# Routed experts on one core: the token and gate lists summed in bf16 in place of f32

## What was changed

The one-hot tile and `tg` become bf16. `tg` holds four columns: the token number less 256, and the gate as three bf16 pieces that sum to it. The pieces are split once for all experts after the gates are known (`gate_pieces`, four VectorE operations), and once more for the further items. A list is now 4 columns wide. The readers add 256 to the number and reduce the three pieces to the gate; the three columns of `tg` are copied for each item from the table of pieces. The table of pieces takes the place that `sel` had, and `sel` moves.

```diff
-        tg = at("tg", [P, NT, 2], F32, c1 + 864)
+        tg = at("tg", [P, NT, 4], BF16, c1 + 864)
-        sel = at("sel", [P, NT, CAP], F32, r1 + 90112)
+        gate_b = at("gate_b", [P, NT, 3, GC], BF16, r1 + 90112)
+        sel = at("sel", [P, NT, CAP], BF16, r3 + 13216)
...
-            return bank(5)[0:CAP, 400:402] if isinstance(j, int) and j < 2 else bank(6)[0:CAP, 0:2]
+            return bank(5)[0:CAP, 400:404] if isinstance(j, int) and j < 2 else bank(6)[0:CAP, 0:4]
...
-            pool.memset(gate_t[:, :, :], 0.0).then_inc(consts_ready, 1)
+            pool.memset(gate_b[:, :, :, :], 0.0).then_inc(consts_ready, 1)
...
-            dve.tensor_copy(tg[:, :, 0:1], tok_id[:, :].unsqueeze(2))
+            dve.tensor_scalar(tg[:, :, 0:1], tok_id[:, :].unsqueeze(2), -MID, None, ALU.add)
...
-                dve.tensor_copy(tg[:, :, 1:2], gate_t[:, :, 0:1]).then_inc(gate_first, 1)
+                gate_pieces(slice(0, NE))
+                dve.tensor_copy(tg[:, :, 1:4], gate_b[:, :, :, 0]).then_inc(gate_first, 1)
+
+            def gate_pieces(cols):
+
+                part = weighed[:, 0:NT, 0:cols.stop - cols.start]
+                with nc.allow_low_precision(reason="three pieces of eight bits hold the 24 bits of a gate"):
+                    step(dve.tensor_copy(gate_b[:, :, 0, cols], gate_t[:, :, cols]))
+                    step(dve.tensor_tensor(part, gate_t[:, :, cols], gate_b[:, :, 0, cols], ALU.subtract))
+                    step(dve.tensor_copy(gate_b[:, :, 1, cols], part))
+                    step(dve.tensor_tensor(gate_b[:, :, 2, cols], part, gate_b[:, :, 1, cols], ALU.subtract))
...
-                dve.tensor_copy(tg[:, :, 1:2], column(gate_t, j))
+                of_j = gate_b[:, :, :, j:j + 1] if isinstance(j, int) else gate_b[:, :, :, bass.ds(j, 1)]
+                dve.tensor_copy(tg[:, :, 1:4].unsqueeze(3), of_j)
...
-                    dve.tensor_copy(g_idx[:, 0:1], rows_j[:, 0:1]).then_inc(index_ready, 1)
-                dve.tensor_copy(hist_idx[:, at_j], rows_j[:, 0:1])
-                dve.tensor_copy(hist_gate[:, at_j], rows_j[:, 1:2]).then_inc(list_read, 1)
+                    dve.tensor_scalar(g_idx[:, 0:1], rows_j[:, 0:1], MID, None, ALU.add).then_inc(index_ready, 1)
+                dve.tensor_scalar(hist_idx[:, at_j], rows_j[:, 0:1], MID, None, ALU.add)
+                dve.tensor_reduce(hist_gate[:, at_j], rows_j[:, 1:4], AX.X, ALU.add).then_inc(list_read, 1)
...
+                gate_pieces(slice(NE, NE + OVER))
                 dve.tensor_copy(items[:, :], item_f[:, :]).then_inc(items_ready, 1)
...
-            dve.tensor_copy(g_idx[:, 0:1], list_at(0)[:, 0:1]).then_inc(index_ready, 1)
+            dve.tensor_scalar(g_idx[:, 0:1], list_at(0)[:, 0:1], MID, None, ALU.add).then_inc(index_ready, 1)
...
+                cols = slice(1, 4) if col else slice(0, 1)
                 for t in range(NT):
-                    last = pe.matmul(list_at(0)[:, col:col + 1], sel[:, t, :], tg[:, t, col:col + 1],
+                    last = pe.matmul(list_at(0)[:, cols], sel[:, t, :], tg[:, t, cols],
                                      start=(t == 0), stop=(t == NT - 1))
```

More of the change, by code:

```diff
@@ L60 @@
 FAR = -10000.0
+MID = 256.0
 KB = 1024
```

## The program it belongs to

```python
SEQ, D_MODEL, N_EXPERTS, TOP_K, D_FF = 512, 1024, 32, 4, 1024

logits = (hf @ w_router) + b_router              # 512 x 32
top_v, top_i = lax.top_k(logits, TOP_K)
gates = jax.nn.softmax(top_v, axis=-1)
# for each expert e: xg = the rows of hf of the tokens that chose e
a = xg @ w1[e] + b1[e]                           # 1024 -> 2048
glu, lin = a[:, :D_FF], a[:, D_FF:]
glu = jnp.minimum(glu, SWIGLU_LIMIT)
lin = jnp.clip(lin, -SWIGLU_LIMIT, SWIGLU_LIMIT)
act = glu * jax.nn.sigmoid(SWIGLU_ALPHA * glu) * (lin + 1)
y = act @ w2[e] + b2[e]                          # 1024 -> 1024
# out[token] += y[row] * gate[row]
```

## The kernel as it stood

| | before |
|---|---|
| median of 3 runs | 1514.66 us (1514.6 to 1514.92) |
| profiled execution | 1529.6 us, its span 1527.8 us |
| TensorE busy | 1469.0 us (96%) |
| VectorE busy | 1232.8 us (81%) |
| ScalarE busy | 999.4 us (65%) |
| DMA | 450.31 MB, mean 295 GB/s |
| share of TensorE in the chain that ended last | 75% |

### Profiler output for the unedited kernel

How to read it: one execution, slowest core, us unless ns; L and a number is a source line. 1 busy time by engine, 2 the same in 40 slices (tenths; PEclk the granted TensorE clock), 3 DMA queues, 4 the chain that set the end, 5 groups by cost and what they waited for, 6 DMA issues and landing times.

```text
span 1527.8 us, 21171 instructions
## 1 busy us (share of the span) xinstructions
PE 1469.0 (96%) x7248; PEld 1188.2 (78%) x7248; DVE 1232.8 (81%) x1228; ACT 999.4 (65%) x848; POOL 355.0 (23%) x219
## 2 busy tenths in 40 slices
PE   6999999957999999999999999999999999999996
PEld 5887678845688888888888888888888888888885
DVE  6545455357799999999999899999999999999884
ACT  4444464144477777777777777777777777777773
POOL 1127272021022222222222222222222222222221
PEclk8999699968999999999999999999999999999998
DMA  7102003265799999999999999999999999999981
GB/s 266 56 1 111 1 1 118 104 252 187 284 390 382 369 371 372 370 359 377 375 377 377 369 378 364 377 372 375 375 369 374 364 374 364 377 371 381 374 310 22
DMA packets 89039, 450.31 MB, mean 295 GB/s; under 512 B 9024, under 2 KB 10064, under 8 KB 56240
## 3 DMA queue, kind: packets, MB, share of 16 engines
q1 hardware_dynamic: 81008, 421.84, 71.7%
q0 software_dynamic: 7392, 25.96, 7.3%
q10 hardware_dynamic: 608, 2.11, 0.3%
HBM read 433.09 MB, written 16.78 MB: 294 GB/s over the span
## 4 chain that ended last, share of the span: by engine, by line
PE 75%; DVE 2%; issue 1%; DMA 0%; ACT 0%; POOL 0%; DVEq 0%; POOLq 0%; ACTq 0%
PE ps L1513 69%; PE ps L1495 2%; PE ps L1525 1%; PE ps L1501 1%; PE ps L1477 1%; DVE w_lo L1176 1%; PE ps L1553 1%; DMA x_tok<-hf_rows,g_idx 0%; DVE lin L1196 0%; DVE x_lo L1181 0%; DVE act_lo L1186 0%; POOL out L524 0%; DVE act_tok L1201 0%; DVE acc L1231 0%; ACT sig L735 0%
## 5 line engine op out<-in xcount | busy, mean ns | idle before, releaser
L1176 DVE TENSOR_TENSOR w_lo<-w,w_hi 128x2048 fp32r<-128x2048 f32 x384 | 860.6, 2279 | 0.0
L715 ACT ACTIVATE w_hi<-w 128x2048 fp32r<-128x2048 f32 x384 | 714.2, 1909 | 103.4 <-PE ps L1513 97.2
L1513 PE MATMUL ps<-w_hi,x_hi 128*128 128x512 f32 x1024 | 290.1, 405 | 1.9 <-DVE x_lo L1181 1.9
L1513 PE MATMUL ps<-w_lo,x_hi 128*128 128x512 f32 x1024 | 276.9, 392 | 0.0
L1513 PE MATMUL ps<-w_hi,x_lo 128*128 128x512 f32 x1024 | 276.6, 392 | 0.0
L523 POOL TENSOR_TENSOR tick<-half_pow 128x1 f32<-128x1 f32 x32 | 160.6, 5018 | 446.6 <-ACT y_tok L751 446.6
L1513 PEld LDWEIGHTS ps<-w_lo,x_hi 128*128 128x128 f32 x1024 | 193.6, 189 | 42.1
L1513 PEld LDWEIGHTS ps<-w_hi,x_lo 128*128 128x128 f32 x1024 | 193.7, 189 | 41.9
L1513 PEld LDWEIGHTS ps<-w_hi,x_hi 128*128 128x128 f32 x1024 | 183.3, 190 | 47.7 <-issue 13.9
L1513 PE MATMUL ps<-w_hi,act_hi 128*128 128x512 f32 x512 | 160.9, 395 | 4.5 <-DVE act_lo L1186 4.5
L1513 PE MATMUL ps<-w_hi,act_lo 128*128 128x512 f32 x512 | 160.3, 394 | 0.0
(11 more groups left out here) (243 smaller groups left out, 1540.3 us busy)
## 6 DMA issues: line engine op xcount, KB each, us to landing
w<-in_w SPq DMA_DIRECT2D x384, 1024.0 KB, 7.5
raw<-in_w_in SPq DMA_DIRECT2D x8, 1024.0 KB, 8.6
raw<-in_w_out SPq DMA_DIRECT2D x1, 4096.0 KB, 12.6
acc<-in_x SPq DMA_DIRECT2D x4, 512.0 KB, 5.4
hf_rows<-hf ACTq DMA_DIRECT2D x4, 512.0 KB, 4.5
out<-acc SPq DMA_DIRECT2D x4, 512.0 KB, 2.6
raw<-in_w_in SPq DMA_DIRECT2D x2, 512.0 KB, 8.5
x_tok<-hf_rows,g_idx POOLq DMA_INDIRECT x34, 8.1
```

The source lines that it names most:

```text
L715: act.activation(w_hi[slot(i, c) % HR][:, :], ring[slot(i, c)][:, :], ACT.Copy).then_inc(hi_done, 1)
L1176: dve.tensor_tensor(w_lo_at[slot(i, c)][:, :], at_c[:, :], w_hi[slot(i, c) % HR][:, :].bitcast(F32), ALU.subtract).then_inc(lo_done, 1)
L1513: last = pe.matmul(bank(b), lhs[:, k, :], rhs[:, cols], start=(begin and j == 0 and m == 0), stop=(end and j == len(pieces) - 1 and m == 2))
```

## Forecast, written ahead of the run

TensorE, never idle from about 400 to 1480 us, was taken as the bound. From 1514.7 us, 16 us came off for 33 shorter lists and 0.5 us was added for VectorE's splitting: 1499.3 us, range 1495.5 to 1504.5 us.

## On the chip

Change in run time: -0.74%.

| | before | after |
|---|---|---|
| median | 1517.6 us (16 executions, 1514.6 to 1529.66) | 1506.82 us (16 executions, 1500.63 to 1516.55) |
| ratio | | 0.9926, 95% interval 0.9906 to 0.9946 |
| profiled execution | 1529.6 us | 1500.63 us |
| span, mean granted clock | 1527.8 us, 0.970 | 1498.8 us, 0.980 |

More executions of the kernel before stand behind this median than behind the one at the top, which had three.

The account below looks back on a forecast made before the run.

Parts of the forecast that it names:

- The cause: From about 400 to 1480 us TensorE is never idle, so passes spared there come off the end: 16 us.
- The price of a list before: In each item, eight f32 passes plus the effect on the four matmuls after: 1.64 us less about 0.91, so 0.73 us.
- The price of a list after: In each item, four bf16 passes at 0.12 us plus 0.12 us for the first large weight load: 0.24 us, 0.49 less.
- The number of lists: The trace's 264 passes make 33 lists; 33 times 0.49 us saved is 16 us.
- What the change adds: VectorE's two gate splittings, some 2 us: first off the path, second perhaps 0.5 us in first item; copy and reduction hidden.
- The base of the sum: Time of the whole kernel before, from which the gain was subtracted: 1514.7 us.
- The range: Span given for the whole kernel's time after the change: 1495.5 to 1504.5 us around 1499.3.
- What was feared: DMA engines already limit the items, which keep their period; only VectorE's 2 us shows: 1516.5 us; no separate chance given.

## Review

### Why the prediction was right in kind and too low in time

**The cause.** The prediction held that the time falls because TensorE, which is never idle from some 400 us on, is spared passes in each item. That is the main cause. A list of tokens was eight f32 passes of TensorE and is four bf16 passes; the steady item went from 35.90 to 35.45 us, 0.447 us each, 12.97 us in 29 items of two executions at nearly the same clock (0.981 and 0.980). With bf16 tiles alone, and none of the gate's pieces, the item took 35.40 us and the kernel 1499.84 us, against 1520.37 for the kernel before in that session. With all of the change but f32 tiles the item took 35.86 us and the kernel 1518.06 us, ratio 1.0001.

**The price of a list before** was put at 0.73 us: 0.63 us for the passes and 0.10 for the slower start of the matmuls behind. That was right: the list and the four matmuls behind it took 1.64 us, where four such matmuls take 0.91. The f32 passes step by 0.078 us on the average, two in the profile to each product, and the bf16 pass by 0.041, one to each: 0.156 against 0.041 us a product. The Trainium skill, FP8 and Floating Point Precision, section TensorE Precision Notes, states that true FP32 is four passes through the array; the trace agrees in time, with a ratio of 3.8.

**The price of a list after** was put at 0.24 us, 0.12 for four passes and 0.12 behind them. It is 0.28: the four passes take 0.16 us (918.74 to 918.90), and the matmuls behind them lose 0.12 (1.03 us in place of 0.91). The estimate of 0.12 for the passes was taken from bf16 products with 128 columns of weights. These step by 0.027 us, and that at a granted clock of 0.50; in a trace where they ran at 1.00 they step by 0.025. The one-hot tile has 96 columns and steps by 0.041 at 1.00. The Trainium skill, TensorE: Matmul & The Clock Gate, section Weight-path perf modes — Fast Weight Load (FWL) and DoubleRow, states that the fast load is on when the number of weights is 128 and the type is not FP32; the traces agree, since the product with 96 columns of weights steps more slowly than the one with 128. The saving of an item was thus 0.45 us, not 0.49.

**The number of lists** was taken as 33, all of them worth the full saving. Thirty of them lie in the steady items, where each gave its 0.447 us. From the first one-hot tile to list 4, counting from 0, the change gained 0.54 us against one trace of the kernel before and lost 0.8 against another (125.16 us against 125.70 and 124.37).

**What the change adds** was put at 0.5 us, for the second splitting of the gates. That splitting cost nothing that two traces can show: without it the clamp of the first item started 50.81 us behind the first one-hot tile, and with it 50.84. The first splitting was off the path as forecast: it ended at 304.14 us, and TensorE waited for the gathered rows until 310.25. But all that is added cost more than 0.5 us. With bf16 tiles alone the stretch from the first one-hot tile to list 4 took 122.18 us, and with the change 125.14 to 125.21, with as many TensorE instructions. TensorE's mean granted clock was lower there, 0.85 to 0.84 in place of 0.86. With the whole change in f32 the stretch took 129.73 us at 0.82, against 125.70 and 124.37 at 0.86 in the kernel before. Together with 0.05 us in each steady item, the additions took back some 4 us of the 17 to 18 that the bf16 tiles alone gained behind the first one-hot tile (1197.1 us to the end, against 1214.3 and 1215.4 before and 1201.0 to 1201.6 in the change). The kernel with bf16 tiles alone left one trace, and the two of the kernel before differ by 1.1 us, so the 4 us are uncertain by about as much. The prediction had put VectorE's new work in a stretch where it would be hidden; that TensorE's clock would be lower there with it stood nowhere in the sum.

All of this makes 13.8 us of gain behind the first tile, in two executions at nearly the same clock, where 15.5 were forecast (16 less 0.5). This is the smaller part of the miss.

**The base of the sum** was 1514.7 us, the median of three executions, and this is the step that failed most. The kernel before took from 1514.46 to 1532.83 us in the later sessions. How long goes with TensorE's mean granted clock: 1515.0 us at 0.982 (median of 12 executions) and 1527.6 at 0.971 (3 executions), with the same kernel. In the profiled execution of before, which took 1529.6 us, TensorE ran at 1.2 GHz for part of attention (mean clock 0.83 from 120 to 180 us, where the profiled execution after had 1.00), and the first one-hot tile came 16 us later than there. The three executions that the sum started from were all at the fast end. Over 16 executions the median of before was 1517.6 us, 2.9 us higher.

**The range,** 9 us wide, took no account of this, and the measured time fell outside it. The measured 1506.82 us lies 7.5 us above the forecast: 2.9 by the base, some 1.6 by the gain that was 13.8 and not 15.4, and the other 3.0 are the distance from 13.8 to the 10.8 of the two medians. That these 3.0 come from which executions stood on either side is argued, not shown, but repeats spread by more: the medians of the two kernels differed by 10.8, 18.3 and 15.7 us in three sessions, and the means of all executions, 69 of before and 34 of the change, by 13.5 us (1519.9 and 1506.4), close to the 13.8 of the traces.

**What was feared** did not come. The DMA engines were named as the next limit, with a busy share of 1.00 at 371 GB/s; they moved 378 GB/s after the change and no engine waited for weights.

**Open.** Why the additions lower the granted clock at the start of the items, and which of them does it, was not settled. The tiles also lie in other places than in the kernel with bf16 tiles alone, and that was not tried by itself. The second splitting is not the reason, since the kernel without it took 125.21 us to list 4 at 0.84, like the change. It fits that none of the change's 34 executions reached the mean clock of 0.982 that 12 of 53 of the kernel before had. Nor was it settled why the four matmuls behind the list take 0.99 us in the kernel with bf16 tiles alone and 1.03 in the change.

### What to carry to other kernels

Small products between large ones cost their full time on an engine that is never idle. Count their steps from start to start, with the slower start of what follows, and take the price of a new form from a row of the same width: a product with 96 columns of weights was dearer than one with 128. Small work on another engine that seems to cost nothing can still cost something: look for it in a kernel without that work, stretch by stretch, with the granted clock of each.

Before a sum for a gain of 1%, look at how far apart single executions lie. A profiled execution 15 us above the median of the timed ones, with a stretch of its unchanged code at 1.2 GHz, says that the base itself is uncertain by more than the term that is being argued over; the difference should be forecast first, and the range widened by that spread.

### What the runs showed of the hardware

A bf16 product with 96 columns of weights steps by 0.041 us at a granted clock of 1.00, and one with 128 columns by 0.025, both with next to nothing to multiply. The second comes from the trace of the change in f32, ahead of the lists, with the clock of that stretch below:

```profile
296.60 0.23 PE L1476 MATMUL ps<-mask,ones_b 128*128 128x32 bf16 x3
296.68 0.18 PE L1476 MATMUL ps<-mask,before_b 128*128 128x32 bf16 x1
...
296.40:297.00 0.60, 0.55 (x18) 0.55 (x18) 0.60 (x1) 0.25 (x1) 0.00 (x0) 1.00 1.03 437
```

The half clock touches the two unequally. In the trace of the change the products with 128 columns stand where the granted clock was 0.50 and step by 0.027 us. The first list's four products with 96 columns, also at 0.50, take 0.48 us from the first start to the last end, where those of a steady list take 0.30: 0.08 us a step in place of 0.04.

```profile
294.69 0.24 PE L1476 MATMUL ps<-mask,ones_b 128*128 128x32 bf16 x3
294.77 0.19 PE L1476 MATMUL ps<-mask,before_b 128*128 128x32 bf16 x1
...
297.81 0.48 PE L1502 MATMUL ps<-tg,sel 128*96 128x1 bf16 x4 [2.55 <-DVE sel L1106]
...
294.50:295.40 0.90, 0.73 (x18) 0.64 (x18) 0.90 (x1) 0.23 (x1) 0.00 (x0) 0.50 1.01 428
297.00:300.00 3.00, 1.63 (x8) 0.90 (x8) 2.39 (x4) 1.00 (x1) 0.60 (x1) 0.50 1.01 362
```

Three products lie between 296.60 and 296.68 us, and three between 294.69 and 294.77. One-hot tiles of 128 columns might be summed faster than those of 96; that was not tried.

Two or four columns in the list made no difference in f32: from its start to that of the next matmul it takes 0.62 us with two (927.74 to 928.36) and 0.63 with four (930.88 to 931.51). And VectorE wrote the one-hot tile in bf16 no faster than in f32, 547 ns and 546 ns by median.
